# A conditioned decoder layer on eight cores: w_ada units, x and W_pq queued in another order

## The diff under test

Unit 0 of `w_ada` and tiles 2 and 3 of x are issued by ScalarE, the rest stays with SyncE. Units 13 and 14 go aside, each once unit 11 or 12 has been read, so the ring holds two fewer. Unit 19 is issued ahead of W_pq 0, and VectorE takes it ahead of the differential group's norm. `xn_hi` is stored by output column, so that G's first four columns of the forgetting group free half of it; W_pq 1 is loaded in two halves there, W_pq 3 ahead of W_pq 1, and W_pq 2 last. ScalarE waits for unit 14 before it writes the forgetting group's probabilities.

```diff
-ASIDE = {3: 0, 4: 1, 5: 2, 6: 3, 11: 0, 12: 1, 20: 0, 21: 1, 22: 2, 23: 3}
+ASIDE = {3: 0, 4: 1, 5: 2, 6: 3, 11: 0, 12: 1, 13: 0, 14: 1, 20: 0, 21: 1, 22: 2, 23: 3}
...
-            [(0, "xn_hi", [P, TT, D], F32R), (16 * KB, "xn_lo", [P, TT, D], F32R)],
+            [(0, "xn_hi", [P, KD, TT, P], F32R), (16 * KB, "xn_lo", [P, TT, D], F32R)],
...
             def load_ada(a):
 
-                if a not in ASIDE and ring_index(a) >= A_SLOTS:
+                if a in (13, 14):
+                    sp.wait_ge(ada_step, 2 * (a - 1))
+                elif a not in ASIDE and ring_index(a) >= A_SLOTS:
...
-            load_ada(0)
-            for kb in range(TT):
+            for kb in range(2):
                 sp.dma_start(xr[:, kb, :], x_in[:, kb, :]).then_inc(x_loaded[kb], 16)
...
-            for a in range(13, 16):
+            for a in range(15, 17):
                 load_ada(a)
             sp.wait_ge(qw_mm, 2 * KD)
             load_o(0)
-            for a in range(16, 19):
+            for a in (17, 13, 14, 18):
                 load_ada(a)
             sp.wait_ge(scores_mm, PASSES)
             load_o(2)
             load_o(3)
+            load_ada(19)
             sp.dma_start(w_pq0[:, :, :, :], w_pq[0]).then_inc(pq_loaded[0], 16)
             sp.wait_ge(g_mm, KD // 2)
             load_o(1)
-            load_ada(19)
             sp.wait_ge(turned, PASSES)
             sp.dma_start(keys_sb[:, :, :], keys).then_inc(keys_loaded, 16)
-            sp.wait_ge(g_mm, KD // 2 + KD)
-            for j in range(1, 3):
-                sp.dma_start(w_pq_sb[j][:, :, :, :], w_pq[j]).then_inc(pq_loaded[j], 16)
             sp.wait_ge(ada_step, 2 * LATE)
             sp.dma_start(w_pq_sb[3][:, :, :, :], w_pq[3]).then_inc(pq_loaded[3], 16)
+            for part in range(2):
+                sp.wait_ge(g_mm, KD // 2 + KD // 2 * (part + 1))
+                ks = slice(KD // 2 * part, KD // 2 * (part + 1))
+                sp.dma_start(w_pq1[:, ks, :, :], w_pq[1, :, ks]).then_inc(pq_loaded[1], 16)
+            sp.dma_start(w_pq2[:, :, :, :], w_pq[2]).then_inc(pq_loaded[2], 16)
...
         @block.scalar
         def _(act):
+            act.dma_start(ada_place(0), w_ada[0]).then_inc(ada_loaded(0), 16)
+            for kb in range(2, TT):
+                act.dma_start(xr[:, kb, :], x_in[:, kb, :]).then_inc(x_loaded[kb], 16)
...
                 values_out(0, d)
+            act.wait_ge(ada_step, 2 * 15)
             for n in range(TT, PASSES):
                 probs_high(n)
...
-            ada_tiles(4)
+            ada_tiles(6)
+            mod_out(4)
             dve.wait_ge(o_sum_mm, 1)
             mean_and_inverse(o_rstd[:, :], ps[:, 6, 0:N_DIFF * OWN], P).then_inc(o_inv, 1)
-            ada_tiles(2)
-            mod_out(4)
...
-                pe.wait_ge(pq_loaded[j], 16)
+                pe.wait_ge(pq_loaded[j], 32 if j == 1 else 16)
```

More of the change, by code:

```diff
@@ L541, in rows_high @@
             def rows_high(kb):
-                act.activation(xn_hi[:, kb, :], xr[:, kb, :], ACT.Copy, scale=rstd_x[:, kb:kb + 1]).then_inc(xn_hi_done, 1)
+                act.activation(xn_hi[:, :, kb, :], xr[:, kb, :].rearrange("p (k j) -> p k j", j=P), ACT.Copy, scale=rstd_x[:, kb:kb + 1]).then_inc(xn_hi_done, 1)
             def values_out(g, d):
@@ L806, in rows_low @@
                 dve.wait_ge(xn_hi_done, kb + 1)
-                V.scalar_tensor_tensor(xn_lo[:, kb, :], xr[:, kb, :], rstd_x[:, kb:kb + 1], xn_hi[:, kb, :].bitcast(F32),
+                V.scalar_tensor_tensor(xn_lo[:, kb, :], xr[:, kb, :], rstd_x[:, kb:kb + 1], xn_hi[:, :, kb, :].bitcast(F32),
                                        ALU.mult, ALU.subtract).then_inc(xn_lo_done, 1)
@@ L1156, in rows_by_probs @@
                 for kb in range(TT):
-                    at = slice(d * P, (d + 1) * P)
-                    done = three(ps[:, bank, cols.start + kb * width:cols.stop], xn_hi[:, kb, at], xn_lo[:, kb, at],
+                    done = three(ps[:, bank, cols.start + kb * width:cols.stop], xn_hi[:, d, kb, :], xn_lo[:, kb, d * P:(d + 1) * P],
                                  pt_hi_of[g][:, kb, kb * width:], pt_lo_of[g][:, kb, kb * width:],
```

## The program it belongs to

```python
def reference(x, c, ...):
    mod = silu(c) @ w_ada + b_ada                    # 1024 x 6144
    sh1, sc1, gt1, sh2, sc2, gt2 = split(mod, 6)
    h = rmsnorm(x, g_pre_mix) * (1 + sc1) + sh1      # 512 x 1024
    y = hybrid_mixer(h, ...)    # 4 differential + 8 forgetting heads, then @ w_o
    x = x + gt1 * rmsnorm(y, g_post_mix)
    h = rmsnorm(x, g_pre_ffn) * (1 + sc2) + sh2
    q = (h @ w_pq)              # 8 heads, two halves of 128 each
    # scores against 2 x 128 sub-keys, top 16 of each, top 16 of their sums
    # out = sum_k gate_k * gelu(peer_u[id_k] . h) * peer_v[id_k]
    y = peer_ffn(h, ...)
    return x + gt2 * rmsnorm(y, g_post_ffn)
```

## Baseline

| | before |
|---|---|
| time, median of 3 (lowest, highest) | 395.02 us (394.81, 396.79) |
| profiled execution, its own time | 396.83 us |
| its span, slowest core (all cores) | 395.0 us (385.0 to 395.0) |
| busy: PE, DVE, ACT, POOL | 64%, 60%, 24%, 20% of the span |
| DMA | 121.26 MB, mean 307 GB/s |
| of it gathers (GpSimd's queue) | 67.80 MB, 50.9% of the engines' time |
| chain that ended last | DMA 52%, PE 33%, DVE 9% |
| first eight ids ready, y_mm | about 175.8 us, about 159.7 us |

### Profiler output for the unedited kernel

The page is one execution under the profiler, slowest core; times in us unless marked ns, Lnnn a source line. Parts: engine busy times, 40 slices in busy tenths (PEclk is TensorE's granted clock), DMA queues, the critical chain, the costliest instruction groups (busy, mean ns, idle before and its releaser), DMA issues.

```text
span 395.0 us, 4715 instructions; the slowest of 8 cores (385.0 to 395.0 us)
## 1 busy us (share of the span) xinstructions
PE 252.2 (64%) x1812; PEld 152.1 (39%) x1812; DVE 236.1 (60%) x556; ACT 94.0 (24%) x198; POOL 77.7 (20%) x104
## 2 busy tenths in 40 slices
PE   3076599998999999981093666506654155641664
PEld 1075149698998986370051411101111011110111
DVE  1269817778987413279756954794447953444443
ACT  3545318337344522220221100120001100000002
POOL 5161000000000000016232333213331233322000
PEclk9669779999999999997586966676666677567856
DMA  6999999999929994999999999999999999999990
GB/s 155 327 304 296 323 279 319 335 327 325 354 75 309 324 320 163 300 328 343 339 341 343 334 337 338 347 302 351 339 338 343 338 348 339 339 313 336 345 333 27
DMA packets 18390, 121.26 MB, mean 307 GB/s; under 512 B 2062, under 2 KB 2318, under 8 KB 5312
## 3 DMA queue, kind: packets, MB, share of 16 engines
q0 software_dynamic: 9616, 67.80, 50.9%
q1 hardware_dynamic: 8672, 53.03, 41.6%
q10 hardware_dynamic: 80, 0.13, 0.1%
HBM read 120.70 MB, written 0.26 MB: 306 GB/s over the span
## 4 chain that ended last, share of the span: by engine, by line
DMA 52%; PE 33%; DVE 9%; ACT 2%; issue 2%; POOL 1%; SPq 0%; POOLq 0%; DVEq 0%
DMA uv_rows<-in_peer_uv,ids 36%; DMA wq_diff<-in_w_q 9%; DMA uv_rows<-in_w_ada 8%; PE ps L1045 5%; PE ps L1342 5%; PE ps L1046 5%; PE ps L1047 5%; PE ps L1110 4%; DVE uv_rows L1003 3%; PE ps L1091 3%; PE ps L1191 2%; PE ps L1054 1%; PE ps L1178 1%; PE ps L1059 1%; DVE diag L1015 1%
## 5 line engine op out<-in xcount | busy, mean ns | idle before, releaser
L1342 PE MATMUL ps<-uv_rows,diag 128*64 128x512 f32 x256 | 92.2, 883 | 88.2 <-DVE diag L1015 88.1
L1003 DVE CUSTOM_DVE_ANT_0 uv_rows<-uv_rows,ps 128x1024 f32<-128x1024 f32 x64 | 77.3, 1220 | 71.4 <-DMA uv_rows<-in_peer_uv,ids 71.3
L442 POOL DMA_INDIRECT uv_rows<-in_peer_uv,ids x64 | 61.8, 965 | 274.4 <-DVE ids L985 151.1
L1342 PEld LDWEIGHTS ps<-uv_rows,diag 128*64 128x64 f32 x256 | 24.2, 200 | 153.4 <-DVE diag L1015 105.0
L686 DVE CUSTOM_DVE_ANT_0 a_raw<-a_raw,silu_row 128x1024 f32<-128x1024 f32 x28 | 33.9, 1253 | 15.2 <-DMA a_raw<-in_w_ada 10.6
L639 ACT ACTIVATE act_sb<-dots 128x4 f32<-128x4 f32 (+2 forms) x19 | 3.9, 207 | 155.8 <-DVE dots L1003 155.8
L1045 PE MATMUL ps<-xt_hi,qw_hi 128*128 128x512 f32 (+3 forms) x64 | 20.7, 323 | 0.0
L1046 PE MATMUL ps<-xt_lo,qw_hi 128*128 128x512 f32 (+3 forms) x64 | 20.5, 320 | 0.0
L1047 PE MATMUL ps<-xt_hi,qw_lo 128*128 128x512 f32 (+3 forms) x64 | 20.5, 320 | 0.0
L686 DVE CUSTOM_DVE_ANT_0 a_aside<-a_aside,silu_row 128x1024 f32<-128x1024 f32 x12 | 14.2, 1217 | 0.0
L780 DVE SCALAR_TENSOR_TENSOR qw_lo<-ps,mod,qw_hi 128x512 fp32r<-128x512 f32 x16 | 12.0, 751 | 2.1 <-ACT qw_hi L520 0.2
(11 more groups left out here) (274 smaller groups left out, 430.9 us busy)
## 6 DMA issues: line engine op xcount, KB each, us to landing
a_raw<-in_w_ada SPq DMA_DIRECT2D x14, 1024.0 KB, 18.2
w_pq<-in_w_pq SPq DMA_DIRECT2D x4, 2048.0 KB, 18.6
a_aside<-in_w_ada SPq DMA_DIRECT2D x6, 1024.0 KB, 24.3
wo_sb<-in_w_o SPq DMA_DIRECT2D x4, 1024.0 KB, 15.1
uv_rows<-in_w_ada SPq DMA_DIRECT2D x4, 1024.0 KB, 23.4
xr<-in_x_in SPq DMA_DIRECT2D x4, 512.0 KB, 14.0
wq_diff<-in_w_q SPq DMA_DIRECT2D x2, 1024.0 KB, 35.4
wk_diff<-in_w_k SPq DMA_DIRECT2D x2, 1024.0 KB, 42.7
```

The source lines that it names most:

```text
L442: pool.indirect_dma_start(uv_rows[:, n % UV_SLOTS, :], None, peer_uv, bass.IndirectOffsetOnAxis(ap=ids[:, n:n + 1], axis=0)).then_inc(uv_l ...
L1003: V.tensor_tensor_reduce(uv_rows[:, slot, 0:D], uv_rows[:, slot, 0:D], ps[:, 5:7, :].rearrange("p a n -> p (a n)"), 1.0, 0.0, ALU.mult, AL ...
L1342: done = mm(ps[half * OWN:(half + 1) * OWN, 0, :], diag[:, g % DIAGS, e, :], uv_rows[:, slot, D + half * HALF:D + (half + 1) * HALF], star ...
```

## Timing with the edit

The edit saved 0.86% of the run time.

The changed kernel takes 392.26 us (median; lowest 391.51) beside 395.67 us of the kernel before on the same chip: ratio 0.9914, 95% interval 0.9892 to 0.9937, so 0.6 to 1.1% faster. In a second series the ratio was 0.9948 (0.9919 to 0.9978). Medians are over all executions; ratios, intervals and ranges of times leave out the few in which the cores of one die ran at a lower clock (409.74 us once, of eight executions of the changed kernel). Forecast were 386.6 us and a gain of 8.6 us; measured are 3.4 us.

A forecast was written before the change was run, and what follows sets the result against it. The kernel was taken as bound by its own DMA: bytes over rate plus idle time ahead. Gains of 2 (first hole), 5.9 (second hole) and 0.7 us (start) sum to 8.6 off 395.0: 386.6 us, range 383.5 to 390.5.

The forecast's parts named there:

- The second hole of the DMA engines: DMA idle at 145 to 155 us: 3.1 MB of unit 19 and W_pq loads close it, 5.9 us gained.
- TensorE's arrival at y: End of the output projection, 159.7 us: claimed to move only by the gain at the kernel's start.
- The first hole: DMA idle at 110 to 120 us: units 13 and 14 aside shrink it from about 7 to 5 us, 2 gained.
- The late units: Last w_ada loads, landing at 192 us: claimed near 178 us, as first gathers start, so DMA stays full.
- The forecast's sum: Over the whole kernel: 2 + 5.9 + 0.7 = 8.6 us off 395.0.
- VectorE is through with the late units: VectorE's work on the last w_ada loads: ends near 191.5 instead of 194.4 us, soon enough for seven gathers in flight.
- The start: First nine microseconds, DMA share 0.84: loading on two queues gives back perhaps 0.5 to 1 us.
- The forecast's own way to a slower kernel: Shared engines land x's last tiles, first units and wq_diff later; eleven row slots set the gathers' pace: 396.5 us.

## Afterwards

### Why the prediction was wrong

The main cause: only the W_pq part of the change pays, and units 13 and 14 aside cost, since VectorE has to wait for unit 13 and makes TensorE late. With unit 19 ahead, x's high part by output column and the new order of W_pq alone, the kernel took 390.3 us, 5.3 us under the kernel before it. With the two-queue start and units 13 and 14 aside alone it took 397.6 us beside 395.1, ratio 1.0060 (1.0036 to 1.0084), or 2.5 us more. The sum, about 2.8 us of gain, is near what the whole change shows (3.4 us, and 0.5% in a second series).

That the wait is the cause shows on every core. From TensorE's first product of the differential probabilities to y (the end of the output projection, 16.9 us ahead of the first gather), it took 47.3 to 47.7 us on all 32 cores of the four kernels in which VectorE hardly waits for unit 13: the one before, both units back in the ring, the W_pq part alone, and unit 15 read first. In the kernels in which VectorE waits for it, that took 47.4 us on cores with a wait of 0.5 us or less, and up to 52.4 (wait 4.2 us) and 53.0 us (wait 4.9 us).

On the slowest cores the span is the time of the first gather plus what follows it:

| kernel | first gather, us | from there to the end, us | span, us |
|---|---|---|---|
| before | 176.7 | 218.3 | 395.0 |
| changed | 178.9 | 211.7 | 390.6 |
| W_pq part alone | 176.2 | 211.9 | 388.1 |
| start and aside units alone | 180.5 | 216.4 | 396.9 |

Point by point:

- **The second hole of the DMA engines (145 to 155 us) would close, 5.9 us gained: right.** The idle time there went from 5.9 us to nothing, and what follows the first gather shrank by 6.4 us on the slowest core with the W_pq part alone (218.3 to 211.9), and by 5.9 us in the mean of the eight. 5.3 us were left in the time.
- **TensorE's arrival at y moves only by the start's gain: this step failed.** It came at 162.0 instead of 159.8 us. Unit 13 was priced as bytes that fill a hole, and that it now lands late was not followed into VectorE's order. In VectorE's program units 13 to 16 stand ahead of the low parts of the probabilities. VectorE waited 4.2 us for it, TensorE 3.6 us for VectorE. With both units back in the ring VectorE's wait for them was gone, and TensorE's was down to 0.8 to 1.2 us; that kernel took 390.8 us.
- **It cost more than the wait.** Having stood, TensorE ran with a granted clock of 0.50, which is 1.2 GHz, from 125 to 130 us (1.00 before), and the 128 value matmuls of the differential group took 5.57 us in the chain that ended last instead of 3.88, the six ahead of them 1.62 instead of 0.92. With the wait of 3.6 instead of 0.8 us that makes 5.2 us; from the first product of the probabilities to y this core took 5.1 us more than the slowest core of before (52.4 to 47.3). It had been 2.9 us ahead and came 2.3 us behind. The chain, first before, then after:

```profile
125.93 0.92 PE ps L1150 x6
126.86 3.88 PE ps L1054 x128
```

```profile
125.80 1.62 PE ps L1156 x6
127.42 5.57 PE ps L1060 x128
```

  By the Trainium skill, "TensorE: Matmul & The Clock Gate", Part 1, the clock has just two levels and drops when the engine idles; the 0.50 behind the wait and the 1.00 up to 120 us agree.
- **The first hole (110 to 120 us) shrinks, 2 us gained: this step failed too.** Between 110 and 125 us the idle time grew, from 7.2 to 11.4 us in the changed kernel and to 11.1 us with the start and aside units alone, as the ring units that used to go out from 116.3 us on had gone out ahead of the hole, and unit 18 and all behind it waited for unit 15, which VectorE now had read at 122.4 us. With these two parts alone the slowest core had moved 50.8 MB by its first gather, 3.8 us later than the 50.6 MB before. What followed was 1.9 us shorter (216.4 instead of 218.3); the 0.2 MB are worth about 0.6 us of it at 0.32 MB per us, and no run shows where the rest comes from.
- **The late units (the last four of w_ada) land near 178 us and DMA stays full, so the gains add up: the landing came as forecast, the rest failed.** The DMA engines were busy until about 177.5 us, but the first gather started at 178.9 us, and they idled 3.8 us from 175 to 185 us. Even with the W_pq part alone and the first gather at 176.2 us they idled 2.2 us from 176 to 180 us. With W_pq early, all that is not gathers has been moved by the first gather (53.7 MB in the changed kernel by length times rate, 53.5 MB by the queues' totals), so nothing is left to move ahead. In the kernel that read unit 15 first, the first hole was down to about 3 us, yet idle time came back at 145 to 155 us (2.8 us on its slowest core) and at 175 to 180 us (3.3 us), and what followed the first gather stayed at 211.4 to 213.9 us. The forecast's sum needed 210.4.
- **VectorE is through with the late units near 191.5 us: right where TensorE was not late.** It was 191.5 us with the W_pq part alone, and 193.7 us in the whole change.
- **The start gains 0.5 to 1 us: not borne out.** With the start alone put back on one queue the kernel took 390.9 us, ratio 0.9872 (0.9848 to 0.9896) beside 0.9914 for the whole change. So two queues gain nothing. In the traces they cost nothing either: TensorE's first product of the probabilities starts at 112.1 us on the latest core with one queue and at 111.8 with two, and the spans are 390.7 and 390.6 us. The 1.4 us between the medians stay open; the intervals overlap.
- **The forecast's own way to a slower kernel (x and the first units later, the row slots setting the pace, 396.5 us) did not come.** Some loads at the start did land later (below), but the first projection started no later for it, at 42.9 to 47.8 us on the eight cores beside 43.0 to 48.3 before.

In numbers of the slowest cores, 390.6 us is 4.2 us above the forecast's sum of about 386.4 for the span: 2.9 us of that is the first gather (178.9 instead of 176.0) and 1.3 us the stretch behind it (211.7 instead of 210.4). In time the miss is 5.7 us (392.3 to 386.6). The rest goes with the forecast having taken its gain off the median of 395.0 us, while the profiled execution, with a span of that same length, took 396.8 us.

Laid on top of the W_pq part (390.3 us), the start alone gave 390.8 us and the aside units alone 390.9 us, with intervals that overlap that of the W_pq part; only the two together gave 392.3 us. So the traces show the cost of the aside units core by core, and the times show it clearly for the pair only.

### What to carry to other kernels

In this kernel idle DMA time ahead of the gathers paid only as long as loads were left to fill it; once these were through before the indices existed, the compute that makes the indices set when the rest could start. When a load is moved back in a queue to fill a hole, look up who reads it, what stands behind that read in the same engine's program, and whether it still lands before the reader comes. A change of several parts is best timed in parts: here one half brought 5.3 us and the other took 2.5 back.

### What the runs showed that was not expected

- **Small loads ahead of large ones on another queue land late.** vec (it holds c) and xo (the core's own tokens of x) go out first on SyncE's queue. With unit 0 and x started on ScalarE's queue at the same time, vec (76.5 KB) took 6.7 us to land instead of 3.0, and xo (256 KB) held ScalarE until 14.2 us on the slowest core; on the same core before, ScalarE read it at 4.9 us. VectorE's first work on unit 0 moved there from 11.0 to 15.8 us. With unit 0 and x put back on SyncE's queue and all else as changed, ScalarE read xo at 4.9 to 5.5 us on the eight cores, beside 9.9 to 14.2 us with the two queues. The timeline of ScalarE after:

```profile
7.43 0.21 ACT L457 ACTIVATE silu_c<-vec 128x8 f32<-128x8 f32 x1 [4.00 <-DMA vec<-in_vecs]
...
14.17 0.63 ACT L463 ACTIVATE square<-xo 128x512 f32<-128x512 f32 x1 [5.02 <-DMA xo<-in_xo_in]
```

  By the Trainium skill, "DMA: Bandwidth & Descriptors", Queues, rings and completion order, each DMA engine takes turns between the queues it has work for, a packet at a time; the late landings agree with that.
- **Neighbouring cores mostly come as an early and a late one.** Before, the first projection starts at 47.6 and 44.2 us on cores 0 and 1, at 46.9 and 43.0 on 2 and 3, but at 46.7 and 47.9 on 4 and 5; with the W_pq part alone at 44.0 and 48.3 on 0 and 1, and at 42.8 and 48.2 on 2 and 3. Which of the two is late changes from kernel to kernel, and the metric takes the late one. Why was not tried.
- **The wait on unit 13 differs from core to core**, from 0.5 us (y at 154.7) to 4.2 us (y at 162.0) in one execution of the changed kernel, so a median core would have shown little of it.
